# State-space stage of a two-layer trunk: the Toeplitz rows with channel outermost, and one transfer for both heads

### What is the reference?

```python
def s5_mixer(u, a_re, a_im, log_dt, b_re, b_im, c_re, c_im, d_skip):
    ...
    mag = jnp.exp(ar * dt)
    ab_re = mag * jnp.cos(ai * dt)
    ab_im = mag * jnp.sin(ai * dt)
    ...
    def per_sequence(ub):
        ug = ub.astype(f32).reshape(L, SSM_GROUPS, SSM_GROUP)
        x_re = jnp.einsum('lgc,gpc->lgp', ug, bb_re)
        x_im = jnp.einsum('lgc,gpc->lgp', ug, bb_im)
        ...
        _, _, s_re, s_im = lax.associative_scan(combine, (a_re_l, a_im_l, x_re, x_im), axis=0)
        y = jnp.einsum('lgp,gcp->lgc', s_re, cr) - jnp.einsum('lgp,gcp->lgc', s_im, ci)
        return y.reshape(L, D_MODEL)
    y = lax.map(per_sequence, u)
    y = y + d_skip.astype(f32) * u.astype(f32)
...
            a, g = jnp.split(jax.nn.gelu(y) @ ssm_w_glu[j], 2, axis=-1)
            x = x + a * jax.nn.sigmoid(g)
```

### What was edited?

The in-power, the impulse response and the token tiles are laid out with the channel outside the position in the chunk (`c s` for `s c`), and the 32 rows of `kern` hold channel and head interleaved. One transfer then writes both heads of a Toeplitz row, on every eighth partition, so there are 8 transfers for each matrix where there were 16 and each carries both heads. Around it the order of work changes: `carried` comes ahead of `inside` in rounds 2 and 3, the zero fill of a bank is on its own, 16 transposes of the identity run before `carried(0)`, one more `mixer_out_T` moves in between the gated products, the products for the first coefficients come ahead of the one for the norm, and the gain is loaded once and spread by GpSimd. Half of the turned powers use TensorE's transpose for a product with the identity. A high-part split and the GELU table load on ScalarE come later, and one low-part split on GpSimd earlier.

```diff
-        bp = sbuf_in(beside)("bp", [P, 2, 2, QP, CH, C])
+        bp = sbuf_in(beside)("bp", [P, 2, 2, QP, C, CH])
...
-                at = (CH - 1 - s) * C
-                for h in range(2):
-                    eng.dma_start(toep[k][at:at + C, h, s:CH, :, :], kern[k][h * C:(h + 1) * C, 0:CH - s, :, :]
-                                  ).then_inc(toep_in[k], 16)
+                eng.dma_start(toep[k][CH - 1 - s:P:CH, :, s:CH, :, :], kern[k][:, 0:CH - s, :, :]
+                              ).then_inc(toep_in[k], 16)
...
             for p in range(PART_SLOTS):
-                if p == 0:
+                if p == 1:
                     pool.wait_ge(state_bottom, ROUNDS)
-                    pool.wait_ge(toep_in[0], 16 * 2 * CH)
+                if p == 2:
+                    pool.wait_ge(toep_in[1], 16 * CH)
                 split_lo(pool, Before, p)
...
-            activation(small[:, 24:25], eps[:, :], ACT.Gelu_apprx_tanh)
...
                     in_power_0(q + 2)
-                    for p in (2 * q, 2 * q + 1):
-                        split_hi(act_e, Before, p)
+                    split_hi(act_e, Before, q)
             chunk_inputs(ROUNDS - 1)
+            act_e.wait_ge(gk_last, 2)
+            act_e.wait_ge(gk_im, ROUNDS - 1)
+            for p in (2, 3):
+                split_hi(act_e, Before, p)
+            activation(small[:, 24:25], eps[:, :], ACT.Gelu_apprx_tanh)
...
-                k = bank(3, 2)[:, 0:QP * n * C].rearrange("p (i s c) -> p i s c", i=QP, s=n)
-                b_of = lambda z: z[:, i, :].unsqueeze(2).to_broadcast([P, QP, n, C])
-                p_of = lambda z: power(z)[:, 0:n, i].rearrange("p s i -> p i s").unsqueeze(3).to_broadcast([P, QP, n, C])
+                k = bank(3, 2)[:, 0:QP * n * C].rearrange("p (i c s) -> p i c s", i=QP, s=n)
+                b_of = lambda z: z[:, i, :].unsqueeze(3).to_broadcast([P, QP, C, n])
+                p_of = lambda z: power(z)[:, 0:n, i].rearrange("p s i -> p i s").unsqueeze(2).to_broadcast([P, QP, C, n])
...
-                    o = bp[:, q % 2, r, :, 1:CH, :]
+                    o = bp[:, q % 2, r, :, :, 1:CH]
...
-            pe.wait_ge(same_ready, 1)
-            pe.wait_ge(sq_done, CH)
-            mm(bank(7)[:, 0:CH], same[:, :, :].rearrange("p a n -> p (a n)"), small[:, 32:32 + CH],
-               start=True, stop=True).then_inc(ss_ps, 1)
             pe.wait_ge(bc_in, 32)
...
             ins.then_inc(pe_prep, 1)
+            pe.wait_ge(same_ready, 1)
+            pe.wait_ge(sq_done, CH)
+            mm(bank(7)[:, 0:CH], same[:, :, :].rearrange("p a n -> p (a n)"), small[:, 32:32 + CH],
+               start=True, stop=True).then_inc(ss_ps, 1)
...
-                        ins = mm(bank(b)[:, k * P:(k + 1) * P], bp[:, q % 2, r, 4 * b + k, :, :].rearrange(
-                            "p s c -> p (s c)"), ident[:, :], start=True, stop=True)
+                        o = bank(b)[:, k * P:(k + 1) * P]
+                        z = bp[:, q % 2, r, 4 * b + k, :, :].rearrange("p c s -> p (c s)")
+                        ins = mm(o, z, ident[:, :], start=True, stop=True) if r else transpose(o, z)
...
-            inside(0)
-            inside(1)
-            carried(0)
-            carried(1)
+            for q in range(2):
+                clear_out(q)
+                inside(q, False)
+            keep_running(16, 1)
+            carried(0, True)
+            carried(1, True)
             mixer_out_T(0)
-            inside(2)
-            carried(2)
+            clear_out(2)
+            carried(2, False)
+            inside(2, True)
             mixer_out_T(1)
-            inside(3)
-            carried(3)
-            mixer_out_T(2)
+            clear_out(3)
+            carried(3, False)
+            inside(3, True)
...
-                if q == 1:
-                    mixer_out_T(ROUNDS - 1)
+                if q in (1, 2):
+                    mixer_out_T(q + 1)
```

More of the change, by code:

```diff
@@ L172, in trunk @@
         x4 = tokens[:, 0:CH * D // 4].rearrange("p (s d) -> p s d", s=CH)
-        h4 = tokens[:, CH * D // 4:].rearrange("p (g s c) -> p g s c", g=C, s=CH)
+        h4 = tokens[:, CH * D // 4:].rearrange("p (g c s) -> p g c s", g=C, s=CH)
         prep = ss("prep", [PAIRS, 14, P])
         a_raw = ss("a_raw", [PAIRS, 2, 2, ST])
+        c_neg = ss("c_neg", [P, 2, PAIRS, C])
+        bb = ss("bb", [P, 2, PAIRS, C])
+        bb_diag = ss("bb_diag", [P, 2, PAIRS, C, 2])
         c_raw = ss("c_raw", [P, 2, 4, 2, ST])
         b_raw = ss("b_raw", [P, 2, PAIRS, C])
[L179 to L184, removed]
+        kern_bt = ss("kern_bt", [P, 2, CH, 2 * QP, C])
+        kern = tuple(kern_bt[2 * C * k:2 * C * (k + 1), 0, :, :, :] for k in range(2))
+        bt = (kern_bt[:, 1, :, :, :].rearrange("p k i c -> p (k i c)").rearrange("p (r i s) -> p r i s", r=2, i=QP),
               x_res[:, :, :].rearrange("p c d -> p (c d)").rearrange("p (r i s) -> p r i s", r=2, i=QP))
         xin = ss("xin", [P, 1 + NCH, 2, PAIRS])
-        state = bp[:, 0, :, :, :, :].rearrange("p r i s c -> p (r i s c)").rearrange(
+        state = bp[:, 0, :, :, :, :].rearrange("p r i c s -> p (r i c s)").rearrange(
             "p (r i n) -> p r i n", r=2, i=PAIRS)
-        bb_diag = ss("bb_diag", [P, 2, PAIRS, 2, C])
         tmp_p = ss("tmp_p", [P, QP * CH * C])
         tmp_v = tmp_p[:, 0:4 * PAIRS]
-        gain_raw = tmp_p[0:G, P:2 * P].rearrange("g (s c) -> g s c", s=CH)
+        gain_raw = tmp_p[0:G, P:2 * P].rearrange("g (c s) -> g c s", s=CH)
+        gain_at = tmp_p[0:G, 2 * P:2 * P + C]
         y_out = tmp_p[:, :].rearrange("p (b t i) -> p b t i", b=2, t=CH)
@@ L207, in trunk @@
         eye2 = ss("eye2", [2 * C, C])
+        by_channel = ss("by_channel", [2 * C, C, 2])
         same = ss("same", [P, 4, NCH])
@@ L304, in trunk @@
         toep_in, inside_done = (sem("toep_in_a"), sem("toep_in_b")), sem("inside_done")
+        gain_spread = sem("gain_spread")
         bb_diag_ready, state_top, state_bottom = sem("bb_diag_ready"), sem("state_top"), sem("state_bottom")
@@ L468, in _ @@
                     :, :, k * (D // 4):(k + 1) * (D // 4)]).then_inc(x32_in, 16)
-            sp.dma_start(gain_raw[:, :, :], norm_mix_g[0:1, :].rearrange("o (g c) -> g o c", c=C).to_broadcast(
-                [G, CH, C])).then_inc(bc_in, 16)
+            sp.dma_start(gain_at, norm_mix_g[0, :].rearrange("(g c) -> g c", c=C)).then_inc(bc_in, 16)
             sp.dma_start(skip_raw[:, :, :], ssm_d[0].rearrange("(h i c) -> i h c", h=2, c=C)).then_inc(bc_in, 16)
@@ L665, in _ @@
                       allow_small_or_imprecise_dtypes=True).then_inc(pool_const, 3)
+            pool.wait_ge(pool_const, CONSTS)
+            step(pool.tensor_copy(by_channel[:, :, :], ident[0:2 * C, 0:2 * C].rearrange("p (h c) -> p c h", h=2)))
             step(pool.memset(same[:, :, :], 0.0))
@@ L672, in _ @@
             ins.then_inc(same_ready, 1)
-            pool.memset(bb_diag[:, :, :, :, :], 0.0)
-            pool.memset(zero[:, :], 0.0).then_inc(zeroed, 1)
+            pool.wait_ge(bc_in, 32)
+            pool.tensor_copy(gain_raw, gain_at.unsqueeze(2).to_broadcast([G, C, CH])).then_inc(gain_spread, 1)
+            pool.memset(zero[:, :], 0.0)
+            pool.wait_ge(coef_ready, 1)
+            pool.memset(bb_diag[:, :, :, :, :], 0.0).then_inc(zeroed, 1)
             t = tmp_p[:, :].rearrange("p (i k c) -> p i k c", i=QP, k=CH)
@@ L765, in _ @@
             for s in range(CH):
-                activation(h4[:, :, CH - 1 - s, :], x4[:, s, :].rearrange("n (g c) -> n g c", g=C), ACT.Copy,
+                activation(h4[:, :, :, CH - 1 - s], x4[:, s, :].rearrange("n (g c) -> n g c", g=C), ACT.Copy,
                            scale=small[:, s:s + 1]).then_inc(h_ready, 1)
@@ L778, in in_power_0 @@
             def in_power_0(q):
-                activation(bp[:, q % 2, :, :, 0, :], bb[:, :, q * QP:(q + 1) * QP, :], ACT.Copy).then_inc(bp_first, 1)
+                activation(bp[:, q % 2, :, :, :, 0], bb[:, :, q * QP:(q + 1) * QP, :], ACT.Copy).then_inc(bp_first, 1)
             act_e.wait_ge(bb_ready, 2)
@@ L788, in _ @@
                 part = slice(h * ST, (h + 1) * ST)
-                activation(bb_diag[part, :, :, h, :].rearrange("p r i c -> p (r i) c"),
+                activation(bb_diag[part, :, :, :, h].rearrange("p r i c -> p (r i) c"),
                            bb[part, :, :, :].rearrange("p r i c -> p (r i) c"), ACT.Copy).then_inc(bb_diag_ready, 1)
@@ L815, in responses @@
                     activation(kern[q // 2][:, :, at:at + 4, :].rearrange("p k i c -> p i k c"),
-                               bank(6 + b)[0:2 * C, :].rearrange("p (i k c) -> p i k c", i=4, k=CH),
-                               ACT.Copy).then_inc(kern_sb, 1)
+                               bank(6 + b)[0:2 * C, :].rearrange("p (i k c) -> p i k c", i=4, k=CH), ACT.Copy
+                               ).then_inc(kern_sb, 1)
             for q in range(ROUNDS):
@@ L1276, in lo_of_output @@
                 dve.wait_ge(hi_sides, 2 * (q + 1))
```

(37 more changed lines are left out.)

### What does the profiler show before the change?

How to read it: one execution, slowest core, us unless ns; L and a number is a source line. 1 busy time by engine, 2 the same in 40 slices (tenths; PEclk the granted TensorE clock), 3 DMA queues, 4 the chain that set the end, 5 groups by cost and what they waited for, 6 DMA issues and landing times.

```text
span 1335.7 us, 20473 instructions
## 1 busy us (share of the span) xinstructions
PE 1265.2 (95%) x7055; PEld 1091.0 (82%) x7055; DVE 1027.1 (77%) x1269; ACT 868.9 (65%) x1074; POOL 67.0 (5%) x73
## 2 busy tenths in 40 slices
PE   2879999999998799999999999999999999999995
PEld 2868888888897588898898898898898898898894
DVE  7965555555545757798998988989989989989994
ACT  7725544444544534777778768768768778778783
POOL 3724000000000001000000000000000000000000
PEclk8899999999999699999999999999999999999998
DMA  7159965554380022999999999999999999999950
GB/s 128 33 109 326 372 202 186 192 183 134 121 302 4 3 94 68 375 387 348 339 370 337 344 368 340 340 375 340 334 380 337 333 379 326 344 376 331 344 217 34
DMA packets 129132, 349.05 MB, mean 261 GB/s; under 512 B 23088, under 2 KB 56048, under 8 KB 117616
## 3 DMA queue, kind: packets, MB, share of 16 engines
q1 hardware_dynamic: 129072, 348.27, 73.4%
HBM read 343.25 MB, written 2.62 MB: 259 GB/s over the span
## 4 chain that ended last, share of the span: by engine, by line
PE 89%; DVE 6%; ACT 2%; SPq 2%; issue 1%; DMA 0%; DVEq 0%; ACTq 0%
PE ps L1846 26%; PE ps L1848 26%; PE ps L1847 26%; PE ps L1676 4%; PE ps L2086 2%; SPq L452 2%; PE ps L1726 1%; PE ps L2127 1%; PE ps L2128 1%; PE ps L1741 1%; DVE xn L1309 1%; PE ps L1763 1%; ACT xn L727 0%; ACT uT L727 0%; DVE sc L1422 0%
## 5 line engine op out<-in xcount | busy, mean ns | idle before, releaser
L444 DVE TENSOR_TENSOR lo<-raw,hi 128x1024 fp32r<-128x1024 f32 (+1 forms) x668 | 754.4, 1170 | 208.3 <-ACT hi L438 192.1
L438 ACT ACTIVATE hi<-raw 128x1024 fp32r<-128x1024 f32 (+1 forms) x674 | 674.2, 1019 | 307.7 <-PE ps L1848 306.8
L1846 PE MATMUL ps<-hi,xeT_hi 128*128 128x512 f32 (+1 forms) x768 | 288.0, 375 | 0.0
L1848 PE MATMUL ps<-hi,xeT_lo 128*128 128x512 f32 (+1 forms) x768 | 285.1, 371 | 0.0
L1847 PE MATMUL ps<-lo,xeT_hi 128*128 128x512 f32 (+1 forms) x768 | 284.9, 371 | 0.0
L1846 PEld LDWEIGHTS ps<-hi,xeT_hi 128*128 128x128 f32 x768 | 144.5, 188 | 19.8 <-issue 0.2
L1848 PEld LDWEIGHTS ps<-hi,xeT_lo 128*128 128x128 f32 x768 | 144.2, 188 | 20.1
L1847 PEld LDWEIGHTS ps<-lo,xeT_hi 128*128 128x128 f32 x768 | 144.3, 188 | 19.7
L1846 PE MATMUL ps<-hi,turned_hi 128*128 128x512 f32 x352 | 137.0, 389 | 2.7 <-issue 2.7
L1848 PE MATMUL ps<-hi,turned_lo 128*128 128x512 f32 x352 | 137.3, 390 | 0.0
L1847 PE MATMUL ps<-lo,turned_hi 128*128 128x512 f32 x352 | 137.1, 389 | 0.0
(11 more groups left out here) (298 smaller groups left out, 1365.0 us busy)
## 6 DMA issues: line engine op xcount, KB each, us to landing
raw<-in_moe_w_gate_up_dram SPq DMA_DIRECT2D x256, 512.0 KB, 6.0
raw<-in_moe_w_down_dram SPq DMA_DIRECT2D x88, 1024.0 KB, 6.6
raw<-in_moe_w_gate_up_dram SPq DMA_DIRECT2D x128, 384.0 KB, 3.9
raw<-in_ffn_w_gate_up_dram SPq DMA_DIRECT2D x44, 512.0 KB, 5.6
raw<-in_attn_w_qkv_dram SPq DMA_DIRECT2D x24, 512.0 KB, 4.6
raw<-in_ffn_w_down_dram SPq DMA_DIRECT2D x22, 512.0 KB, 4.5
raw<-in_ssm_w_glu_dram SPq DMA_DIRECT2D x16, 512.0 KB, 6.2
raw<-in_attn_w_o_dram SPq DMA_DIRECT2D x8, 512.0 KB, 11.3
```

What stands on the lines that cost most here:

```text
L438: nc.scalar.activation(hi[at.slot(p)][:, 0:at.width(p)], raw[r][:, cols], ACT.Copy).then_inc(hi_ready, 1)
L444: dve.tensor_tensor(lo[at.slot(p)][:, 0:at.width(p)], raw[r][:, cols], hi[at.slot(p)][:, 0:at.width(p)].bitcast(F32), ALU.subtract).then_i ...
L1846: mm(o, left[0], right[0], start=first, stop=False)
L1848: return mm(o, left[1], right[0], start=False, stop=last)
```

### How fast was the old version?

| | |
|---|---|
| median of 3 timed runs | 1339.81 us (1338.77 to 1340.45) |
| the profiled execution: its own time, and its span | 1337.39 us, 1335.7 us |
| busy: PE, DVE, ACT, POOL | 95%, 77%, 65%, 5% |
| share of the chain that ended last: PE, SPq (issue of transfers) | 89%, 2% |
| TensorE, pieces of the chain for round 2: zero fill, `inside`, `carried`, `mixer_out_T` | 0.39, 1.01, 1.90, 0.93 us |
| `impulse` ends, TensorE then idle until | 80.2 us, 84.4 us |
| TensorE idle again before the zero fill of round 2 | 3.07 us |
| last mixing transposes, a round's first product of the gated stage after it | 107.52 us, 108.61 us |

### What did the forecast say?

Issuing of transfers bound the kernel, afterwards the scan: gated product 7.3 us sooner, 0.7 us saved at the start, less about 1.1 us for a turned round and up to 1 us for idle transposes; net about 6, 1333.8 us, range 1331 to 1337.5.

### What happened to the run time?

The kernel now needs 0.77% less time.

| | before | after |
|---|---|---|
| median of the timed runs | 1340.13 us (1338.77 to 1341.65, 4 runs) | 1329.85 us (1329.52 to 1330.16, 4 runs) |
| ratio, 95% interval | | 0.9923 [0.9908, 0.9938] |
| the profiled execution: its own time, and its span | 1337.39 us, 1335.7 us | 1329.52 us, 1327.8 us |
| scan's first step on VectorE | 63.47 us | 60.44 us |
| `carried(0)` starts | 88.53 us | 82.32 us |

The kernel is faster by 10.3 us in the medians. The two profiles differ by 7.9 us of span: that of before was taken in an execution near the low end of that kernel's times.

A forecast was written before the change was run, and what follows sets the result against it.

The forecast's parts named there:

- half as many transfers: Toeplitz transfers before the output rounds: their issuing bound the kernel; halved, the scan binds instead and the gated product starts 7.3 us sooner.
- the gated product: One more turned round inside it costs about 1.1 us; the chain GELU, high part, low part may leave a short wait.
- The forecast of the landing: First eight Toeplitz transfers issued by about 78.5 us, landed by about 81; second eight issued by about 86.8, landed by about 89.
- The stretch behind the scan: TensorE from the scan's first states, near 85.1 us, to the gated product: 12.2 us, ending at 97.3.
- The idle transposes: The 16 transposes before carried(0) may cost up to 1 us if the first matrix lands late.
- what happens ahead of the scan: At the start, the coefficients' transposes ahead of the norm's product may save 0.7 us.
- the same sum: 7.3 us sooner gated product, 0.7 us saved at the start, less about 1.1 and up to 1 us: net about 6.
- The strongest case for slower: VectorE's 20 in-power operations, strided innermost, take 1.6 us for 1.09: 10 us added, near 1342 us; slower by over 0.2%: 0.05.

### Why was the prediction wrong?

Forecast was 1333.8 us with a range of 1331 to 1337.5; measured was 1329.85 us, 1.2 us under the range. The direction and the main mechanism were right, the gain was too small.

**The main cause of the gain, foreseen: half as many transfers.** The 32 SBUF-to-SBUF transfers of the Toeplitz rows were issued back to back for 22.4 us, and TensorE waited 4.17 us for the first matrix and 3.07 us for the second. The timeline of the kernel before, 60 to 125 us:

```profile
84.37 0.45 PE L1777 MATMUL ps<-zero 32*128 32x512 bf16 x1 [4.17 <-DMA toep_a<-kern]
84.75 1.94 PE L1783 MATMUL ps<-toep_a,uT 128*32 128x128 f32 x32
...
87.15 1.46 PE L1783 MATMUL ps<-toep_a,uT 128*32 128x128 f32 x32
...
96.25 0.39 PE L1777 MATMUL ps<-zero 32*128 32x512 bf16 x1 [3.07 <-DMA toep_b<-bp]
```

Afterwards there were 16, in bursts of 6.18 and 6.70 us, and TensorE waited 0.3 us for the first matrix and not at all for the second. The products of rounds 0 and 1 behind the first wait took 1.94 and 1.46 us before, at a granted clock of 0.64 (84 to 86 us) and 0.75 (86 to 90 us), and 1.08 us each afterwards, at 1.00. With two transfers for each row put back alone, layout and order as changed, the kernel took 1337.6 us, 7.8 us more than the changed kernel's 1329.85 us. With the 16 transposes of the identity left out of both, it took 1334.65 us with two transfers and 1331.11 us with one, 3.5 us apart. The profiles of the last pair have the gated product 4.3 us apart (98.74 and 94.42 us). So about 4 us are shown to be the number of transfers by itself. Of the rest of the 7.8 us a part came from the idle transposes, which the late landing put on the path, and a part from slow stretches of the clock that differ from one execution to the next.

In the two profiles the gated product starts 10.1 us sooner (94.43 for 104.56). 3.0 us of this the scan had already when it began. From the scan's first step to the gated product it was 41.1 us before, 38.2 with two transfers for each row and no idle transposes, and 34.0 in the changed kernel. So the number of transfers gives 4.2 us there. The first 2.9 us are the rest of the change: a turned round of 0.93 us that moved behind this point, and about 2 us less wait for the second matrix (0.91 for 3.07 us), as `carried` now comes ahead of `inside`. No run took that order back with 16 transfers, so this last share is read from the waits. With 8 transfers the order is worth nothing: with `inside` first the kernel took 1330.21 us.

**The forecast of the landing was close.** It had 8.4 us from the first issue of the first matrix to its landing, and 8.2 us for the second. The trace has `inside(0)` start 8.0 us after the first issue (69.53 to 77.52 us), and the second had landed by 8.6 us after its first issue (77.80 to 86.36 us).

**The stretch behind the scan came out as forecast, the gated product less so.** Forecast were 12.2 us from `carried(0)` to the gated product, measured 12.1. From there to the next stage's first normalised block the changed kernel took 1.8 us longer (50.6 for 48.8 us), where the forecast had 1.1 us and perhaps a short wait: the turned round that moved in between the gated products cost about 1.2 us, and the chain of GELU, high and low part left a wait of some 0.35 us.

**The idle transposes, for which up to 1 us was taken off, cost nothing in the profile of the changed kernel.** They filled the wait for the scan, and without them `carried(0)` started at the same time (82.31 for 82.32 us). That holds only where the impulses before them ran at the full clock. In three other profiles with 8 transfers the first sixteen matmuls of the impulses took 3.4 to 3.6 us for 1.91, and the transposes then held `carried(0)` up by 0.9, 1.1 and 1.9 us (estimates, from the end of `inside(1)` or the first scanned states, whichever came later, to the start of `carried(0)`).

**The step that failed: what happens ahead of the scan.** The forecast gave it 0.7 us, "the coefficients' transposes ahead of the norm's product". The scan began 3.0 us earlier (60.44 for 63.47 us). The terms it left out or sized too small are these.

- Half of the turned powers by transposes: the term was left out of the sum. It was worth 1.3 us in the profiles: with products for all again, TensorE needed 24.1 us instead of 22.8 from the first turned power to the last chunk input. The kernel took 1332.06 us, 2.2 us more; its profile has late impulses besides. The page before allowed its pricing: the 64 turned powers stood there as 128 matmuls, and the tile `c_raw` had 16 matmuls for 8 products and 8 for 8 transposes.
- GpSimd's fill of `bb_diag` moved behind the coefficients: also left out. It was worth about 1.0 us (0.7 to 1.2 by the spread of the other profiles): with the fill early again, the first turned power started at 35.30 instead of 34.27 us. The kernel took 1332.01 us, 2.2 us more, of which in its profile late impulses and the idle transposes behind them make about 1.1. Before the change the fill and one small VectorE operation overlapped, as the timeline of the kernel before, 3 to 8 us, shows:

```profile
4.18 1.80 POOL L673 MEMSET bb_diag<- 128x2048 f32 x1
...
4.71 1.80 DVE L1131 TENSOR_SCALAR prep<-prep 32x128 f32<-32x128 f32 x1
...
6.55 0.21 DVE L1132 TENSOR_SCALAR prep<-prep 32x128 f32<-32x128 f32 x1
```

  The same shape takes 1.80 us and then 0.21 us. The long one ends at 6.51 us, 0.07 us behind GpSimd's second, smaller fill (5.92 to 6.44 us). With the early fill put back into the changed kernel it ends at 6.47 us, 0.08 us behind the fill (4.59 to 6.39 us). In the changed kernel the fill runs from 13.97 to 15.77 us, beside VectorE's `tensor_tensor` operations of 0.19 us, and holds none of them up. The Trainium skill, "SBUF — State Buffer", section "Who interferes with whom", says that `tensor_scalar` can take a port pair that VectorE shares with GpSimd, that whoever comes first holds it for its whole instruction, and that a VectorE instruction with two SBUF inputs contends with a GpSimd instruction that reads SBUF and not with one that only writes it. The traces agree: 1.80 us beside the fill for the one, 0.19 us beside it and behind it for the other.
- TensorE's order of the coefficient products: the 0.7 us that was forecast. What is left for it and the small edits around it is 35.87 - 35.30 = 0.6 us, from one profile each, where equal programs spread by up to 0.5 us; no run took it back alone.

With 3.0 us instead of 0.7 the same sum gives 8.3 us, and the traces differ by 8.3 us where the next stage's first normalised block stands (153.3 and 145.0 us). That it fits so well is partly luck: the idle transposes cost some 0.9 us less than was taken off, while the gain from the scan to the gated product was 7.1 us for 7.3 and the stretch behind it grew by 1.8 us for 1.1.

**The strongest case for slower did not occur.** VectorE with the powers' stride innermost took 1087 ns for 1088, so the 10 us that this case was priced at did not come.

**What stays open: the last 2 us.** The medians differ by 10.3 us, the profiles by 7.9. The profiled run of before took 1337.39 us, near the low end of that kernel's 28 timed runs beside these kernels (1337.1 to 1343.5 us), while the changed kernel's lay within 0.7 us. The forecast took the median as its base and all its terms from one execution at the low end. Two stretches of slow clock, each in some profiles and not in others, can make such a difference. One is at the impulses: behind the same idle time of 1.24 us their first sixteen matmuls took 1.91 us in four of the eight profiles and 3.4 to 3.6 us in the other four. Before the change the transfers followed on the impulses directly, where afterwards the scan sets the path. The other lies far behind the change, in the mixture of experts. The windows from 512 to 523 us (columns: stretch, its length, busy time of PE, PEld, DVE, ACT and POOL, granted clock, DMA share, GB/s), for the changed kernel:

```profile
512.00:523.00 11.00, 10.52 (x73) 9.61 (x74) 5.04 (x8) 3.15 (x3) 0.00 (x0) 1.00 0.01 1
```

and for the same kernel without the idle transposes, whose profile had agreed with it at 145 us:

```profile
512.00:523.00 11.00, 10.87 (x61) 10.65 (x62) 3.32 (x4) 1.02 (x1) 0.00 (x0) 0.69 0.01 1
```

The first expert product starts at 521.2 us instead of 518.7, and the span is 2.8 us longer. The profiles of before and of the changed kernel have neither stretch. No profile of an execution of before from the upper end of its spread was taken, so that one of the two made its median higher is argued and not shown.

### What carries over to other kernels?

Where a queue issues many small transfers that one consumer awaits, count them and multiply by the issue pace in the trace (0.66 to 0.84 us each here, from 16 to 256 KB); a layout that lets one transfer carry what two carried halves the issues, though the bytes stay the same. Price every edit in a diff from the rows, the small ones too: here a moved fill and a transpose for a product made the scan begin some 2.3 us sooner, where all of the change together gained 10.3 us. Before a difference of 2 or 3 us between two medians is given to an edit, look in the profiles for where it arises: here up to 2.8 us arose in a stage that the edit doesn't touch. Idle work that keeps an engine busy is free only as long as the wait that it fills exists; it lay on the path, for 2.4 us, when the transfers came late, and for 0.9 to 1.9 us when the work before it did.

### What did the runs show of the hardware?

- A transfer's issue time on SyncE's queue hardly depended on its size: the median was 589 ns for the transfers of one head (16 to 128 KB), and 593 to 610 ns for those of both heads (32 to 256 KB), with twice the bytes from twice the source partitions. The mean pace rose a little, from 0.66 and 0.74 us to 0.77 and 0.84 us, as a burst of either kind holds one or two issues of about 1 to 1.8 us.
- A float32 product of 128x128 with the identity ran as two matmuls and a transpose of the same tile as one: 64 and 32 for 32 powers. In the changed kernel, at a granted clock of 1.00 (46 to 57 us), 8 products took 2.05 us and 8 transposes 1.33 us.
- A `tensor_scalar` of 32x128 that started during a GpSimd fill ended 0.07 to 0.08 us behind the fills, after 1.67 and 1.80 us for 0.21 us; `tensor_tensor` operations of 0.19 us beside the same fill weren't held up.
- The granted clock differed between executions behind the same short idle time. The windows of the trace from 60 to 72 us, where the impulses run, show it (columns: stretch, its length, busy time of PE, PEld, DVE, ACT and POOL, granted clock, DMA share, GB/s), first for the changed kernel:

```profile
60.00:72.00 12.00, 11.60 (x101) 10.18 (x102) 11.53 (x67) 6.36 (x10) 0.05 (x1) 1.00 0.37 111
```

and for the one with `inside` first, whose program is the same up to there:

```profile
60.00:72.00 12.00, 11.98 (x80) 9.73 (x81) 11.91 (x70) 5.50 (x8) 0.00 (x0) 0.75 0.22 86
```

TensorE had idled 1.24 and 1.25 us before. The clock of 1.00 is the level of 2.4 GHz throughout, the 0.75 a mixture of both levels, and the last impulse ended 2.5 us later.
